# Attention with the softmax maximum, queries on partitions, and the first norm's squares added on GpSimd

**Trace summary.** The page is one execution under the profiler, slowest core; times in us unless marked ns, Lnnn a source line. Parts: engine busy times, 40 slices in busy tenths (PEclk is TensorE's granted clock), DMA queues, the critical chain, the costliest instruction groups (busy, mean ns, idle before and its releaser), DMA issues.

```text
span 2559.7 us, 43005 instructions; the slowest of 8 cores (2552.9 to 2559.7 us)
## 1 busy us (share of the span) xinstructions
PE 2401.0 (94%) x15896; PEld 1490.8 (58%) x15896; DVE 1710.6 (67%) x2331; ACT 1197.7 (47%) x1395; POOL 657.4 (26%) x662
## 2 busy tenths in 40 slices
PE   2999999999999999988998999899999989999998
PEld 1555665656666656654665566466556656655655
DVE  5666786786886876845584668448556844856673
ACT  2451551632634534545454555536545552655452
POOL 0232341331432422410141034014202400420340
PEclk9899999999999999999999999999999999999999
DMA  5558565564665665653476367447636754683593
GB/s 107 120 82 160 84 114 100 94 119 84 100 120 86 103 110 88 105 94 63 76 113 112 66 103 124 87 79 113 105 67 100 118 98 75 106 149 62 101 156 96
DMA packets 69483, 258.44 MB, mean 101 GB/s; under 512 B 7328, under 2 KB 16800, under 8 KB 66208
## 3 DMA queue, kind: packets, MB, share of 16 engines
q0 software_dynamic: 56736, 237.66, 55.5%
q1 hardware_dynamic: 12544, 18.04, 2.7%
HBM read 484.91 MB, written 8.39 MB: 193 GB/s over the span
## 4 chain that ended last, share of the span: by engine, by line
PE 77%; DVE 10%; ACT 6%; issue 4%; DMA 2%; POOL 1%; DVEq 0%; ACTq 0%; SPq 0%; POOLq 0%
PE ps L733 43%; PE ps L743 17%; PE ps L696 4%; PE ps L614 4%; PE ps L491 2%; PE ps L647 2%; DVE h L1136 2%; PE ps L756 2%; DVE U L1217 2%; DVE ft L1411 1%; DMA wr<-w_up 1%; ACT ft L1065 1%; DVE ft L1413 1%; DVE U L1219 1%; ACT ft L847 1%
## 5 line engine op out<-in xcount | busy, mean ns | idle before, releaser
L733 PE MATMUL ps<-h,wr 128*128 128x342 bf16 (+6 forms) x8448 | 1293.3, 314 | 14.3 <-DVE ft L1413 6.9
L733 PEld LDWEIGHTS ps<-h,wr 128*128 128x128 bf16 x8448 | 824.9, 98 | 474.1 <-issue 33.9
L1065 ACT ACTIVATE ft<-ps,vecs_sb 128x732 f32<-128x732 f32 (+5 forms) x528 | 491.3, 938 | 539.1 <-PE ps L733 538.6
L1631 POOL TENSOR_TENSOR G<-ft 128x732 bf16<-128x732 f32 (+5 forms) x264 | 443.5, 1680 | 798.8 <-DVE ft L1413 700.5
L1411 DVE SCALAR_TENSOR_TENSOR ft<-ps,vecs_sb,ft 128x732 f32<-128x732 f32 (+5 forms) x528 | 502.0, 951 | 190.6 <-ACT ft L1065 189.3
L743 PE MATMUL ps<-G,wr 128*128 128x366 bf16 (+9 forms) x3520 | 543.8, 312 | 0.4 <-DVE x_sb L1420 0.4
L1413 DVE SCALAR_TENSOR_TENSOR ft<-ps,vecs_sb,ft 128x732 f32<-128x732 f32 (+5 forms) x528 | 503.3, 953 | 57.2 <-DVE ft L1411 2.8
L743 PEld LDWEIGHTS ps<-G,wr 128*128 128x128 bf16 x3520 | 336.9, 97 | 196.4 <-issue 15.0
L1420 DVE TENSOR_TENSOR x_sb<-ps,x_sb 128x366 f32<-128x366 f32 (+6 forms) x192 | 99.3, 523 | 300.2 <-PE ps L743 232.6
L1069 ACT ACTIVATE ft<-ft 128x732 f32<-128x732 f32 (+5 forms) x264 | 207.8, 787 | 78.3 <-DVE ft L1413 77.2
L1514 POOL DMA_DIRECT2D wr<-w_up x264 | 153.6, 582 | 319.7 <-PE ps L743 307.0
(11 more groups left out here) (76 smaller groups left out, 1180.5 us busy)
## 6 DMA issues: line engine op xcount, KB each, us to landing
wr<-w_up POOLq DMA_DIRECT2D x264, 512.0 KB, 5.4
wr<-w_down POOLq DMA_DIRECT2D x92, 704.0 KB, 7.6
sw<-w_q POOLq DMA_DIRECT2D x12, 1024.0 KB, 9.3
sw<-w_o POOLq DMA_DIRECT2D x12, 1024.0 KB, 9.0
x_sb<-xT SPq DMA_DIRECT2D x2, 2928.0 KB, 34.7
sw<-w_pool POOLq DMA_DIRECT2D x6, 512.0 KB, 7.8
x_sb<-xT SPq DMA_DIRECT2D x4, 752.0 KB, 10.8
yT<-x_sb SPq DMA_DIRECT2D x16, 170.0 KB, 3.8
```

The lines of the kernel that those rows point to most:

```text
L733: z = e.matmul(pair(u, col, col + n), lhsT=uw[:, k, gv, :], rhs=h[:, k, a:a + n], start=k == 0, stop=k == 7)
L1065: e.activation(out=F_of(i)[:, 0:W], in_=pair(u, off + 2, off + 2 + W), func=AF.Identity, bias=vcol("cb", l * 44 + fc), scale=vcol("cw", cw ...
L1631: e.tensor_tensor(G[:, j, 0:W], F_of(i)[:, 0:W], F_of(i + 1)[:, 0:W], ALU.mult).then_inc(mul, 1)
```

**Timings so far.**

| | before |
|---|---|
| time, median of 3 (lowest to highest) | 2559.89 us (2559.19 to 2560.5) |
| the profiled execution's own time | 2561.2 us |
| its span, slowest core | 2559.7 us |
| PE (TensorE matmul) busy | 2401.0 us, 94% |
| DVE (VectorE) | 1710.6 us, 67% |
| ACT (ScalarE) | 1197.7 us, 47% |
| POOL (GpSimd) | 657.4 us, 26% |
| PE in the chain that ended last | 77% |
| granted clock of the slowest core | 0.99 |

**Reference program.**

```python
def rmsnorm(x, g):
    return x * lax.rsqrt(jnp.mean(x * x, axis=-1, keepdims=True) + EPS) * g

def swa_sink_attention(q, k, v, sinks):
    ...
    s = jnp.einsum('bnqkgd,bnskd->bnkgqs', qb, kw) * (HEAD_DIM ** -0.5)
    band = (si > qi) & (si <= qi + BLK)       # keys in (t-WINDOW, t]
    ...
    s = jnp.where(mask, s, -jnp.inf)
    m = jnp.maximum(jnp.max(s, axis=-1, keepdims=True), sink)
    p = jnp.exp(s - m)
    denom = jnp.sum(p, axis=-1, keepdims=True) + jnp.exp(sink - m)
    pr = (p / denom).astype(v.dtype)
    o = jnp.einsum('bnkgqs,bnskd->bnqkgd', pr, vw)
    ...
for l in range(DEPTH):
    h = rmsnorm(x, norm1_g[l])
    x = x + (pool_mixer(h) if l < 2 else attention(h) @ w_o + b_o)
    h = rmsnorm(x, norm2_g[l])
    x = x + conv_ffn(h)                        # up 1024 -> 5632, down 2816 -> 1024
    # after layer 1: k, v = split(rmsnorm(x, kv_norm_g) @ w_kv + b_kv)
return rmsnorm(x, final_g)
```

**Patch.**

- Attention has queries on partitions. A unit's scores over 256 keys are formed for 8 heads in two PSUM pairs. Of the two key blocks each query and key column uses just one, so VectorE merges them into 128 columns (`copy_predicated`), adds the sink as column 129 and takes the negative maximum. ScalarE makes eight exponentials of 129 columns, each with the maximum as bias and the row's sum as second output. VectorE inverts the sums, GpSimd multiplies the probabilities, and TensorE transposes them with eight matmuls by the identity. ScalarE copies the result out; VectorE masks it for the previous block and GpSimd for the own block; four V-matmuls follow, and ScalarE copies their result.
- Transposes of a unit come three steps after its scores and the V-matmuls four steps after; the plan's weights change with that. Keys are scaled by 1/8 when K is written. Four more V blocks are made for the halo units.
- For tiles 1 to 11 GpSimd adds the squares of the first norm over the eight channel chunks, and TensorE has one ones-matmul per half tile instead of eight. The norm's products start later in the up stage and some steps have two.
- The later loads of x wait for other events.

```diff
 # plan: pipelined steps of attention
+    seq = [(g, u) for part in (ua, ub) for g in range(2) for u in part]
+    steps.append((at(i), at(i - 3), at(i - 4), 5 + i if i < 3 else None, o))
...
-        out.append(0.1 if qc is not None else 0.3 if os_ else 1.0)
+        out.append((0.0 if sc_u is None else 0.7) if qc is not None else 0.6 if os_ else 1.0)
...
 def early_steps(t, j):
-    if t == 0:
-        return 2 if j > 9 else 0
-    return 1
+    return 1 if t > 0 or 7 <= j < 13 else 0 if t == 0 and j < 7 else 2
...
 # TensorE
+            def sum_stats(dst, u, sem_full, n):
+                e.wait_ge(sqs, nss.up())
+                e.matmul(dst, lhsT=ones[:], rhs=ssum[:, 0:n], start=True, stop=True).then_inc(sem_full[u.p], 1)
...
+                        for ab in range(2):
+                            for x in range(2):
+                                for k in range(2):
+                                    col = x * 512 + (2 * ab + k) * nq
+                                    z = e.matmul(pair(u, col, col + nq), lhsT=ebuf[nT % 3][0:nq, 4 * ab + 2 * x + k, 0:128], rhs=masks[0:nq, 4, 0:nq], start=True, stop=True)
...
-                                z = e.matmul(out if nq == 128 else hq(out), lhsT=KT[64 * x:64 * x + 64, g, ks:ks + rows],
-                                             rhs=h[64 * x:64 * x + 64, 4 * g:4 * g + 4, c0:c0 + nq], start=True, stop=True)
+                            for k in range(2):
+                                for x in range(2):
+                                    col = x * 512 + k * 256
+                                    z = e.matmul(pair(u, col, col + 256, 0, nq), lhsT=h[64 * x:64 * x + 64, 4 * g + 2 * ab + k, c0:c0 + nq],
+                                                 rhs=KT[64 * x:64 * x + 64, g, ks:ks + 256], start=True, stop=True)
...
-                        for what in range(2):
-                            for k, (rows, ks, vb, mask) in enumerate(parts):
-                                    lhs = ones1[0:rows, :] if what == 0 else V[0:rows, vb * 128 + g * 64:vb * 128 + g * 64 + 64]
+                        for k, (v, pb) in enumerate(((vb, ppr[nO % 2]), (vd, pdi[nO % 2]))):
+                            for x in range(2):
+                                z = e.matmul(PS[64 * x:64 * x + 64, 3072 + u.p * 512:3072 + u.p * 512 + 4 * nq], lhsT=V[:, v * 128 + g * 64:v * 128 + g * 64 + 64],
+                                             rhs=flat(pb, nq)[:, x, :], start=k == 0, stop=k == 1)
...
 # ScalarE: transposes out, then the unit's output, then exponentials
+                            z = e.activation(out=ptr, in_=pair(u, 0, 1024), func=AF.Identity)
+                        e.activation(out=h[:, 4 * g:4 * g + 4, c0:c0 + nq], in_=hq(bank(u, 0, 4 * nq)), func=AF.Identity).then_inc(dfree[u.p], 1)
+                            for k in range(4):
+                                i = 4 * ab + k
+                                z = e.activation(out=ebuf[n_ % 3][0:nq, i, 0:129], in_=heads(u, nq)[:, k, 0:129], func=AF.Exp,
+                                                 bias=nmax[0:nq, n_ % 2, i:i + 1], accum_out=den[0:nq, n_ % 2, i:i + 1])
...
 # VectorE
+                            e.copy_predicated(v[:, :, 0:128], masks[0:nq, 2, :].bitcast(mybir.dt.uint16).unsqueeze(1).to_broadcast([nq, 4, 128]), v[:, :, 128:256]).then_inc(mrg, 1)
+                            e.tensor_copy(v[:, :, 128:129], reps[0:nq, so:so + 4].unsqueeze(2)).then_inc(mrg, 1)
+                            e.tensor_reduce(nmax[0:nq, n_ % 2, 4 * ab:4 * ab + 4], v[:, :, 0:129], mybir.AxisListType.X, ALU.max, negate=True).then_inc(ngm, 1)
+                        e.reciprocal(rden[0:nq, k, :], den[0:nq, k, :]).then_inc(rcp, 1)
+                            z = e.tensor_tensor(ppr[nT % 2].rearrange("p (c q) -> p c q", c=8), ptr.rearrange("p (c q) -> p c q", c=8),
+                                                masks[:, 0, :].unsqueeze(1).to_broadcast([128, 8, 128]), ALU.mult)
...
 # GpSimd
+                            z = e.tensor_tensor(pdi[nT % 2].rearrange("p (c q) -> p c q", c=8), ptr.rearrange("p (c q) -> p c q", c=8),
+                                                masks[:, 1, :].unsqueeze(1).to_broadcast([128, 8, 128]), ALU.mult)
+                        e.tensor_tensor(p, p, rden[0:nq, k % 2, :].unsqueeze(2).to_broadcast([nq, 8, 128]), ALU.mult).then_inc(nrm, 1)
...
+                e.tensor_tensor(acc, v0[:, 0:2, :], v0[:, 2:4, :], ALU.add).then_inc(sqa, 1)
+                e.tensor_tensor(acc, acc, v1[:, 0:2, :], ALU.add).then_inc(sqa, 1)
+                e.tensor_tensor(acc, acc, v1[:, 2:4, :], ALU.add).then_inc(sqa, 1)
+                e.tensor_tensor(ssum[:, 0:n], acc[:, 0, :], acc[:, 1, :], ALU.add).then_inc(sqs, 1)
```

More of the change, by code:

```diff
@@ L61, in rep_layout @@
     off = 0
-    for name, n in [("bv", 128), ("sink", 16), ("invcnt", 128)]:
+    for name, n in [("bv", 128), ("sink", 32), ("invcnt", 128)]:
         lay[name] = off
@@ L135, in host_prep @@
         rep[:, rl["invcnt"]:rl["invcnt"] + 128] = inv.reshape(1, 128)
[L136 to L145, removed]
+        masks = np.zeros((128, 5, 128), np.float32)
+        masks[:, 0] = row > col
+        masks[:, 1] = row <= col
+        masks[:, 2] = col <= row
+        masks[:, 3] = (col > row) * (-1e30 if first else 0.0)
+        masks[:, 4] = row == col
         m = {"xT": xt, "vecs": vec, "reps": rep, "masks": masks}
@@ L234, in unit_steps, with at @@
     q0, e, ms, mid = att_shape(l, m)
-    seq = [(0, u) for u in us] + [(1, u) for u in us]
-    nu = len(us)
+    ua = [u for u in us if u == "halo" or u < mid]
+    ub = [u for u in us if u not in ua]
+    seq = [(g, u) for part in (ua, ub) for g in range(2) for u in part]
     n = len(seq)
-    last0 = n - 1 - sum(1 for u in us if u != "halo" and u >= mid)
-    steps = [(None, None, c, []) for c in range(4)]
+    steps = [(None, None, None, c, []) for c in range(5)]
+    begin = 2 * len(ua) + 4
     todo = list(range(8))
-    for i in range(n + 1):
+    for i in range(n + 4):
         o = []
[L243 to L246, removed]
+        if i >= begin:
+            k = -(-len(todo) // (n + 4 - i))
+            o = [todo.pop(0) for _ in range(k)]
+        def at(k):
+            return seq[k] if 0 <= k < n else None
+        steps.append((at(i), at(i - 3), at(i - 4), 5 + i if i < 3 else None, o))
     return steps
@@ L456, in v_allocs @@
             a, b = KV_RANGES[i]
[L457 to L466, removed]
+            ts = list(range(max(a, -128), b, 128))
+            out = [(ts[k:k + 4], vblk(ts[k])) for k in range(0, len(ts), 4)]
+            return out + ([([-132, -4, -130, -2], 17)] if i == 0 else [])
         def unit_parts(l, m, u):
@@ L633, in attn @@
                         g, un = pr_u
[L634 to L641, removed]
-                        for what in range(2):
-                            for k, (rows, ks, vb, mask) in enumerate(parts):
-                                pb = pb_of((2 * pi + k) % 4)
-                                for x in range(2):
-                                    lhs = ones1[0:rows, :] if what == 0 else V[0:rows, vb * 128 + g * 64:vb * 128 + g * 64 + 64]
-                                    z = e.matmul(pair(u, what * 512, what * 512 + n, 64 * x, 64 * x + 64), lhsT=lhs,
-                                                 rhs=pb[0:rows, x * 512:x * 512 + n], start=k == 0, stop=k == 1)
-                            z.then_inc(full[u.p], 1)
+                        c0, nq, ks, vb, vd = unit_parts(l, m, un)
@@ L823, in sides @@
                         yield from attn(t + 1)
-            e.wait_ge(csetup, 3)
-            for _ in early(0, False):
-                pass
+            e.wait_ge(csetup, 2)
+            first_norm()
             for _ in pool(0):
@@ L994, in attn @@
-                    for hf, dc in os_:
+                    for dc in os_:
                         upd.append(P.next())
@@ L1143, in early @@
                 T = en - base
-                uA, uB = B.next(2), B.next(2)
-                for _ in range(4):
+                uA, uB = B.next(1 if joint else 2), B.next(1 if joint else 2)
+                for _ in range(8):
                     yield
@@ L1292, in attn @@
                 q0, en, ms, mid = att_shape(l, m)
-                n_ = 0
-                np_ = 0
-                done = {"o": 0}
+                n_ = nT = 0
+                last = None
                 def o_update(hf, dc, u):
@@ L1335, in attn @@
-                    if pr_u is not None:
-                        e.wait_ge(full[pu.p], pu.f0 + 2)
-                        e.wait_ge(lex, nl.n)
-                        e.tensor_tensor(h[:, 4 * g:4 * g + 4, c0:c0 + nq], hq(pair(pu, 512, 512 + n)), hq(L), ALU.mult).then_inc(free[pu.p], 1)
-                        np_ += 1
-                    for (hf, dc), u in zip(os_, ous):
-                        o_update(hf, dc, u)
-                    if m == 0 and os_ and os_[-1][1] == 7:
+                    before = last
@@ L1343, in attn @@
```

(48 more changed lines are left out.)

383 lines of the change are left out of this document (221 added, 162 removed).

**Estimate beforehand.** The prediction took TensorE to bound the kernel, busy for 94% of the span. It summed -20 for TensorE's work, +15 and +10 for attention steps and +5 for the up stage to +10 us: 2570 us, range 2536 to 2612.

**Effect.** The edit cost 5.1% of the run time.

| | before | after |
|---|---|---|
| undisturbed runs, us | 2559.19 to 2560.77 (4) | 2689.35 to 2690.81 (3) |
| ratio, 95% interval | | 1.0508 [1.0487, 1.0529] |
| profiled execution | 2561.2 us | 2690.81 us |

What follows compares the result with a forecast made beforehand.

Steps and rivals of the forecast that it cites:

- TensorE's own work falls by some 20 us: Whole kernel: fewer norm matmuls, transposes replacing denominator matmuls, and narrower scores together cut TensorE's work by some 20 us.
- 24 had been put down for the norm matmuls: First norm, eleven of twelve tiles: sixteen ones-matmuls become two; the 154 removed are worth about 24 us.
- the terms came to 3: Attention on TensorE: 42.0 us of denominator matmuls go, transposes add about 35 us, scores up to 10 us.
- 5 us in the up stage for VectorE and the gate: Up stage: more norm products per column block load VectorE and GpSimd's additions delay the gate, 5 us more.
- GpSimd's two products of 4.7 us a unit make an uncovered step last 5 us: Attention steps without a down group: GpSimd's products take about 4.7 us, so a step lasts about 5 us, not 4.
- 15 us for steps without a down group and 10 us for steps with one: Attention: some 14 uncovered steps lengthen to about 5 us, costing 15 us; filled ones lengthen towards 5.2 us, costing 10.
- The way to the other side (2540 us): Attention: down groups and three-step distance hide GpSimd and exponentials as before, giving about 2540 us; chance of faster 0.37.

**Why the forecast of a small loss fell short by a factor of thirteen.**

**The main cause.** The six attention stages grew by 128 us on one core: 72 us of idle time, about 50 us of work at half clock, 7 us of work. More than half of it has one cause. A unit's softmax became one serial chain that holds two of the three PSUM pairs: scores, merge, sink column, maximum, eight exponentials with eight readouts of their sums, and only then the pairs are free for the next scores. No turn of a core was shorter than 5.21 us, whether TensorE had 0 or 22 down matmuls in it; a turn of the kernel before took 4.84 us with a whole down group and down to 2.50 us with none. So in the 19 steps of a core without a down group TensorE idled 2.4 us each, 46 us in all. With the exponentials cut from eight to two a unit, GpSimd's scaling cut to an eighth and the maximum shortened, turns fell to as little as 2.96 us and the six attention stages from 882 to 794 us, against 751 before: 87 of the 130 us that they had gained. In the part of the stages in which scores are formed, idle time and half of the low-clock time had risen from 32 to 104 us; with these cuts they are back at 31. Left out in those kernels are the subtraction of the maximum, the sums and most of the scaling, so this is the price of the chain, not a kernel to use.

**The second part.** Behind the last scores of a stage the same sum rose from 18 to 59 us, and the three cuts left 49 of it. There the V-matmuls of the last units wait 16 us for the mask products, with no more scores or transposes between, and the output projection waits 26 us, where it waited 10. The forecast had no term for this stretch. No run changed it alone, so its cause is read from the waits and not shown.

**The half clock.** In the attention stages TensorE's idle time rose from 63 to 135 us, and its busy time at low clock from 14 to 114 us (core 6). The granted clock falls to 0.5, that is 1.2 of 2.4 GHz, in stretches of 3.4 to 10.2 us. The low-clock time inside the attention stages grew with the idle time from kernel to kernel: 89 us idle and 40 us at low clock with all three cuts, 104 and 68 without the shortened maximum, 120 and 88 with the exponentials cut alone, 134 and 115 in the changed kernel on cores that had no stretch at 0.81. With the transposes made three times over, so that TensorE waited less, 56 us of added work made the stages only 18 us longer and cut the low-clock time by a third. So each microsecond of added idle time came with about 1.7 lost (72 idle, 50 by the clock). The Trainium skill gives the reason in "TensorE: Matmul & The Clock Gate", section "What's actually happening": the engine is throttled by default and activity releases it. The trace agrees: both levels are in it, 0.5 and 1.0, and one of the falls to 0.5 came after 2.23 us of idle time with 0.39 us of work behind it.

Now the forecast, point by point.

- **TensorE's own work falls by some 20 us.** Right in direction, and smaller. Counted at full speed, all of TensorE's work fell by 12 us (2381 to 2369 us, core 6): 20 us less in the up stages, where 24 had been put down for the norm matmuls, and 7 us more in the attention stages, where the terms came to 3. The eight transposes a unit cost 40 us, not 35, and replaced 42. The scores were busy 11 us longer (43.2 to 53.8), about as estimated, but half of that is work at half clock.
- **5 us in the up stage for VectorE and the gate.** Right as a wait: VectorE was busy for 18.89 of 20 us, and the up matmuls waited 12.9 us for it, where they had waited 6.9. In the sum it did not show, because TensorE's other waits fell: its idle time in the up stages was 19 us before and after.
- **GpSimd's two products of 4.7 us a unit make an uncovered step last 5 us.** The size was near (2.26 + 2.05 us), the role wrong. With GpSimd's scaling cut to an eighth the attention stages stayed at 881 us: its result is used three steps later, and its time is hidden.
- **15 us for steps without a down group and 10 us for steps with one.** This is the step that failed; the attention stages grew by 128 us. The forecast named the score pairs, held through maximum and exponentials, and its length of a turn, about 5 us alone and up to 5.2 us with a down group, was near the 5.21 us measured: that was partly luck, since it came from the busy time of GpSimd. Its price was wrong. It counted some 14 uncovered steps at 1 us; there were 19 with 2.4 us of idle TensorE each, the 43 with a group still held 23 us, and to this came half-clock work and the stretch behind the last scores. What counts is the sum of everything between a pair's scores and its release, on three engines one after the other, and what TensorE can reach in that time. ScalarE had no term at all: eight exponentials and readouts take 2.76 us a unit (until the next instruction starts), where before two exponentials held their pairs for 1.93 us together. The readouts alone were 544 instructions of 0.22 us; without them the eight took 2.18 us from first start to last end, with them 2.90.
- **No term for the clock.** Idle time was priced at face value; about 50 of the 128 us were work at 1.2 GHz.
- **The way to the other side (2540 us),** that the down groups hide the new work, failed for the same reason: a down group covers time only if its place comes while the chain runs. In one turn of 5.42 us on core 6 scores waited 2.23 and 1.01 us for their pairs, and the down group behind them in TensorE's program began only after them and the V-matmuls, 4.6 us into the turn.

**What was hidden under it.** With two exponentials instead of eight the stages fell by 33 us only, for a second limit came up: VectorE's mask product then began while a GpSimd product ran, and 14 of 64 took 1.0 to 3.48 us instead of 0.65. With GpSimd's scaling cut to an eighth as well they were short again (0.90 us at most) and 24 us came back. With the readouts alone left out it was the same: 12 of 64 took 2.8 to 3.3 us. The Trainium skill states it in "SBUF — State Buffer", section "Who interferes with whom": a VectorE instruction with two SBUF inputs contends with a GpSimd instruction that reads SBUF, and the one that comes second blocks. The trace agrees: a product that started 0.23 us ahead of GpSimd's took 0.65 us; one that started in the last 0.37 us of a GpSimd product, with the next one close behind, took 2.78 us and ended 0.56 us after the second.

**What stays open.** With all three cuts the attention stages are still 43 us longer than before, 31 of it behind the last scores of a stage. About 13 us are waits of the output projection that the profile puts down to the second norm: 22.8 us in the changed kernel and with each of the cuts in attention, 19.9 us with the old weights of the plan, 9.8 us before. Why these grew was not tried. Nor is it known why cores of the changed kernel fell into one stretch of 151 us at a clock of 0.81, which made the slowest core some 23 us longer; with the old weights, on another chip, six cores had one of 150 to 155 us at the same place. And one order was not tried: VectorE merges both halves of a unit before the first maximum. In the turn of 5.42 us the first half was merged 1.62 us before the second; with its maximum taken at once, the exponentials could start about that much sooner (an estimate from the rows of that turn).

**What to carry to other kernels.**

Before a stage is made of more steps on more engines, add up what lies between the first write of a PSUM buffer and its release, across engines, and divide by the buffers that can be in flight; that is the turn, and the busy shares of the engines (48% and 40% here) say nothing about it. Price the idle time of TensorE above face value when it comes in many short pieces (here 1.7 us for each). And when a long step is made short, look at what it had kept apart.

**What the runs showed of the hardware.**

- An exponential with a row sum as second output is two instructions on ScalarE: 0.38 us for 128x129 and 0.22 us for the readout. Back to back, the pair comes every 0.345 us, and the exponential alone about every 0.26 us (2.18 us for eight).
- A mask product of 128x1024 bf16 on VectorE takes 0.65 us. If it starts while a GpSimd product of the same size is running it ends about 0.56 us after that one, or after the next one if that follows at once: up to 3.48 us.
- Cores can hold a granted clock of 0.81, between the two usual levels, for up to 211 us; an up stage in it took 124.7 instead of 105.2 us. In one execution of the kernel with the squares alone on GpSimd, two cores of a die had it at the end and the other two of the same die at the start.
